# Six zero products and two of x as warm-up, key copies ahead of the splits of pair 2, first weight read earlier, in a decoder layer on eight cores

## The chip, the cores and the metric

The kernel runs on all eight NeuronCores of one Trainium2 chip, four to a die. Each core has TensorE (matrix products), ScalarE, VectorE, GpSimd and SyncE (which issues the transfers), a local memory SBUF and an accumulation memory PSUM of eight banks. Every core runs the same program on its own share of the work, without talking to the others. The metric is the device time of the slowest core in microseconds (us).

## What is computed

One decoder layer over 512 tokens of 1024 features, in float32:

```python
h = rmsnorm(x, pre_norm_g[layer])
proj = h @ w_in[layer]
...
kc = compress_blocks(apply_rope(kv(k_cmp), cos, sin), cmp_k_pos[layer], cmp_k_w1[layer], cmp_k_w2[layer])
vc = compress_blocks(kv(v_cmp), cmp_v_pos[layer], cmp_v_w1[layer], cmp_v_w2[layer])
o_cmp, o_slc = nsa_compressed_and_selected(qa, kc, vc, apply_rope(kv(k_slc), cos, sin), kv(v_slc))
o_win, _ = banded_attention(qa, apply_rope(kv(k_win), cos, sin), kv(v_win), SWA_WINDOW - 1)
...
o_b = dilated_mixture(apply_rope(heads(q_b), cos, sin), apply_rope(heads(k_b), cos, sin), heads(v_b))
...
mixed = jnp.concatenate([o_a * jax.nn.silu(z_a), o_b * jax.nn.silu(z_b)], axis=-1)
x = x + rmsnorm(mixed @ w_out[layer], post_norm_g[layer])
```

Mixer A has 8 query heads of 64 features over 2 key heads, with a compressed, a selected and a window branch and sigmoid gates; with 512 tokens all 8 blocks are selected. The compressed branch folds overlapping runs of 32 keys to one by a small network, which gives 31 compressed keys. Mixer B has 8 heads with three dilated windows, mixed by their denominators.

## The kernel before

Each core owns 64 queries and computes the keys and values that they need itself. x comes transposed, features on the 128 partitions, as 8 chunks of 512 tokens. A precise product is made of three on TensorE: every float32 operand is split into a high part, rounded to a shorter format (ScalarE, `split_high` for weights), and a low part, the rest (VectorE, `split_low`); `three`, `parts` and `first_chunk` multiply high by high, low by high and high by low.

The work is laid out in 16 periods and a last one. A period has one panel tile (`PANELS`: key and value panels of mixer A, 4 pairs, then `kb` and `vb` of mixer B, 4 tiles each), computed in two halves by `main_half(p, 0)` and `main_half(p, 1)`, and between the halves smaller pieces of work of the heads. TensorE runs its list in the order in which it is written at the end of the kernel; every other engine has its own written list, and they meet at semaphores. An engine handles its list in order, so an instruction that waits holds everything behind it. Weight tiles go through 14 buffers (`raw` and `late_raw`), filled by SyncE, which waits for the last user of a buffer ahead of each load.

The start: GpSimd clears `ones`, `eps` and the 128x128 tile `vbd` and then raises the semaphore `zeroed`; TensorE waits for it and runs `WARM_UP` = 5 products of `vbd` by `vbd` (all zeros) into a bank that is overwritten later (L798), waits for the first chunk of x, runs `WARM_DATA` = 3 products of x by x into the same bank (L801), and goes on with the first chunk of the real work (`first_chunk`: L1074, L1077 and L1080, four products each, once for the key and once for the value weights, 24 in all). It needs the high part of the first key weights, which VectorE makes (L631). Behind it come L827, L831 and L834 with the other weights and chunks.

Around period 9: ScalarE's list has `split_high(10)`, the high part of tile `kb` 2, then the two small copies of the compressed keys' high part `kbd_h` (L482), then `exps(0)` and `exps(1)`, the exponentials of the first two score tiles (L378), the exponentials of the compressed scores, `exps(2)`, `exps(3)`, and `read_weights(0)`, the copy of the first transposed weights out of PSUM bank 2 into `pt` (L385). VectorE's list has `split_low(10)` (L550), then the low part `kbd_l` (L705), then the masks and maxima of the scores (L591) and the products with the reciprocal denominators (`norm`, L602). TensorE has `main_half(9, 0)`, the compressed keys' product (L1023), `main_half(9, 1)`, the compressed scores (L805 to L807), `scores(0)` (L926), the query tiles `qb` (L872), `scores(1)`, `transposed(0)` (L956), `main_half(10, 0)` (L827, L831, L834), `transposed(1)`, `main_half(10, 1)`, `transposed(2)`. `transposed(n)` writes bank 2, so it waits until `read_weights(n - 1)` has emptied it; it also waits for the products of `norm(n // 2)`. `transposed(0)` is called transposition 0 below, and so on.

Of the kernel before, what the change touches and what calls it, by code (L numbers as in the profile page):

```python
# [8 lines left out]
ACT = mybir.ActivationFunctionType  # L9
# [6 lines left out]
P = 128  # L16
# [60 lines left out]
def fills(k):  # L77
# [4 lines left out]
START = [("x", 0), ("w", 0), ("w", 1), ("x", 1), ("s", 0), ("s", 1), ("xs", 0), ("x", 2), ("x", 3), ("s", 2), ("sq", 0),  # L82
         ("s", 3), ("xs", 2), ("x", 4), ("x", 5), ("s", 4), ("xs", 4), ("sq", 2), ("s", 5), ("angle", 0), ("x", 6), ("x", 7),
         ("s", 6), ("sin", 0), ("sq", 4), ("sq", 6), ("xs", 6)]
WARM_UP, WARM_DATA = 5, 3


SPLIT = ("k", "v", "kb", "vb")
# [17 lines left out]
def hymba_kernel(nc, x_first, x_singles, x_pairs, xo, posi, w_narrow, w_wide, w_gate, pos_k, pos_v, w2k_in, w2v_in, post_g,  # L106
                 consts, out):
    ctx = ExitStack()
    with ctx:
        def sb(name, shape, dt=F32):  # L110
            return ctx.enter_context(nc.sbuf_tensor(name, shape, dt))
# [70 lines left out]
        vbd = sb("vbd", [P, P])  # L182
# [6 lines left out]
        ang = sb("ang", [P, 6, NF])  # L189
        trn, red, tab = (sb(n, [P, 2, 6, NF]) for n in ("trn", "red", "tab"))  # L190

        ssq, ones, eps = sq[:, 2, :], sb("ones", [P, 1]), sb("eps", [P, 1])

        var, std, rn = sb("var_v", [P, 6]), sb("std_v", [P, 6]), sb("rn", [P, 6])
        rh, rg = sb("rh", [P, 1]), sb("rg", [P, 1])
# [150 lines left out]
        @block.gpsimd  # L346
        def _(pool):
            G = nc.gpsimd
            G.memset(ones[:, :], 1.0)
            G.memset(eps[:, :], EPS)  # L350
            G.memset(vbd[:, :], 0.0).then_inc(zeroed, 1)
            G.memset(h1vt[:, :, :, :], 0.0)
            G.memset(kbd_h[:, :], 0.0)
            G.memset(kbd_l[:, :], 0.0).then_inc(zeroed, 1)

        @block.scalar
        def _(act):
            A = nc.scalar
            act.wait_ge(zeroed, 1)
            A.activation(y_stat[:, 6:7], vbd[:, 0:1], ACT.Copy)  # L360

            def split_high(p):
                k = FIRST[p]
                loaded(act, k)
                if p >= WB:
                    act.wait_ge(w_used, FIRST[p - WB] + 1)
                c = columns(k)
                A.activation(r32(w_h[:, p % WB, c]), raw_tile(k)[:, c], ACT.Copy).then_inc(w_hi, 1)  # L368
# [51 lines left out]
            for job in START:  # L420
# [20 lines left out]
                x_loaded(act, c)  # L441
                A.activation(r32(x_h[:, c, :]), xraw[:, c, :], ACT.Copy, scale=gpre[:, c:c + 1]).then_inc(x_hi, 1)  # L442
            split_high(7)
            A.activation(y_stat[:, 7:8], eps[:, :], ACT.Sqrt)
            act.wait_ge(var_done, 1)
            A.activation(std[:, :], var[:, :], ACT.Sqrt).then_inc(std_done, 1)
# [22 lines left out]
            for p in range(9, 16):  # L469
                if p == 10:  # L470
                    read_aux("qb", stack[:, 1, :], rn[:, 5:6])
                if p == 12:
                    act.wait_ge(h1_tr, 1)
                    read_aux("w1v", h1_sb[:, :], 0.5)
                if p < 15:
                    split_high(p + 1)
                if p == 9:
                    act.wait_ge(c_mm, 1)
                    act.wait_ge(zeroed, 2)
                    for g in range(2):  # L480
                        rows = slice(HD * g, HD * g + HD)
                        last = A.activation(r32(kbd_h[rows, CP * g:CP * g + NB]), ps[rows, 2, NB * g:NB * g + NB], ACT.Copy)  # L482
                    last.then_inc(c_hi, 1)
                    exps(0)
                    exps(1)
                    act.wait_ge(cs_shift, 1)
                    A.activation(cs[:, :, :, :], cs[:, :, :, :], ACT.Exp, scale=SCALE).then_inc(cs_exp, 1)
                    exps(2)
                    exps(3)
                    read_weights(0)  # L490
                if p == 10:
                    read_weights(1)
                    read_weights(2)
                    exps(4)
                    exps(5)
                    read_weights(3)
                if p == 11:
                    act.wait_ge(q_tr, 2)
                    A.activation(qb_t[:, :, :].rearrange("p i s -> p (i s)"), ps[:, 2, 0:256], ACT.Copy).then_inc(qb_read, 1)
                    for t, r in enumerate(r_dilated):  # L500
                        panel_ready(act, 2, t)
                        A.activation(kb_sb[:, t, :], ps[:, 5 + t, :], ACT.Copy, scale=r).then_inc(kb_evac, 1)
                    read_weights(4)
                    exps(6)
                    exps(7)
                if p == 12:
                    read_weights(5)
                    read_dilated_keys(0)
                    read_dilated_keys(1)
                    read_weights(6)  # L510
                    h1_tanhs(1, 4)
                    read_dilated_keys(2)
                    read_dilated_keys(3)
                if p == 13:
                    read_weights(7)
                    for n in range(8, 12):
                        exps(n)
                    act.wait_ge(pct_tr, 1)
                    A.activation(pct[0:2 * CP, :], ps[0:2 * CP, 4, 0:256], ACT.Copy).then_inc(pct_read, 1)
                if p == 14:  # L520
                    act.wait_ge(co_mm, 1)
                    A.activation(oc[:, :], ps[:, 4, 0:256], ACT.Copy).then_inc(co_read, 1)
                    for n in range(8, 12):
                        read_weights(n)
                if p == 15:
                    dilated_values(2)
# [9 lines left out]
        def _(dve):  # L536
# [159 lines left out]
                                   ps[:, 2, 0:4 * NB], ALU.add, ALU.mult).then_inc(h1_done, 1)  # L696
            block_build(1, 3)
            for p in range(9, 16):
                if p < 15:
                    split_low(p + 1)  # L700
                if p == 9:
                    dve.wait_ge(c_hi, 1)
                    for g in range(2):
                        rows = slice(HD * g, HD * g + HD)
                        last = V.tensor_tensor(r32(kbd_l[rows, CP * g:CP * g + NB]), ps[rows, 2, NB * g:NB * g + NB],  # L705
                                               kbd_h[rows, CP * g:CP * g + NB], ALU.subtract)
                    last.then_inc(c_done, 1)
                    dve.wait_ge(m_load, 16)
                    mask(0)
                    mask(1)  # L710
                    dve.wait_ge(cs_mm, 1)
                    flat = cs[:, :, :, :].rearrange("p j g c -> p (j g) c")
                    link(V.tensor_tensor(flat, ps[:, 3, 0:4 * CP].rearrange("p (k c) -> p k c", k=4),
                                         cadd.unsqueeze(1).to_broadcast([P, 4, CP]), ALU.add))
                    link(V.tensor_reduce(cden[:, 0, :], flat, AX, ALU.max))
                    V.tensor_tensor(flat, flat, cden[:, 0, :].unsqueeze(2).to_broadcast([P, 4, CP]), ALU.subtract)\
                        .then_inc(cs_shift, 1)
                    norm(0)
                    mask(2)
                    mask(3)  # L720
                    norm(1)
# [70 lines left out]
        def _(pe):  # L792
# [2 lines left out]

            pe.wait_ge(zeroed, 1)
            for _ in range(WARM_UP):
                T.matmul(ps[:, 7, 0:P], vbd[:, :], vbd[:, :], start=True, stop=True)  # L798
            pe.wait_ge(x_load[0], 16)
            for _ in range(WARM_DATA):  # L800
                T.matmul(ps[:, 7, 0:P], xraw[:, 0, 0:P], xraw[:, 0, P:2 * P], start=True, stop=True)  # L801
# [251 lines left out]
            def norm_sum(n):  # L1053

                if n == 0:
                    pe.wait_ge(sq_summed, 1)
                c = KEYS + n
                if n < 5:
# [269 lines left out]
```

## Time and profile before

| | us |
|---|---|
| median of three runs | 136.21 |
| lowest | 135.25 |
| the profiled execution's own time | 135.96 |
| its span, slowest core (2) | 134.0 |
| spans of cores 0 to 7 | 131.8, 131.5, 134.0, 132.1, 131.6, 133.7, 132.1, 132.9 |
| TensorE busy, core 2 | 128.0 (96%) |
| VectorE, ScalarE busy | 67.1, 63.1 |

One of the three runs, of 154.58 us, was disturbed. The span is counted from the first to the last instruction of a core; the execution's own time has 1.96 us more. The chain that ended last is TensorE's for 91% of the span. In the rows, PE is TensorE's products, PEld its loads of stationary weights, DVE is VectorE, ACT is ScalarE, POOL is GpSimd. A float32 product that is not split is recorded as two instructions, so five warm-up products appear as ten. Ends of products are modelled, so their starts are the safer numbers.

### The profile page before, as it was taken

The page shows a single profiled execution, that of the slowest core. Times are in us where ns is not written, and L with a number is a line of the kernel's source. Part 1 is how long each engine was busy: PE and PEld are TensorE (multiplying, and loading weights), DVE is VectorE, ACT ScalarE, POOL GpSimd, SP SyncE. Part 2 cuts the span into 40 slices and gives each one's busy share as a digit, 9 for nine tenths or more (in the row PEclk, how much of TensorE's full clock was granted, in tenths as well). Part 3 has the DMA queues.
Part 4 walks back from the last instruction along what each step waited for, and adds up shares of the span by engine and source line. Part 5 has one row for each costly group of instructions (what it writes and reads, how often), then busy time and mean ns, then how long its engine had stood idle before and what let it go on. Part 6 is the DMA issues. An engine that isn't in the chain of part 4 may idle for free.

```text
span 134.0 us, 2257 instructions; the slowest of 8 cores (131.5 to 134.0 us)
## 1 busy us (share of the span) xinstructions
PE 128.0 (96%) x884; PEld 104.0 (78%) x884; DVE 67.1 (50%) x177; ACT 63.1 (47%) x123; POOL 0.8 (1%) x10
## 2 busy tenths in 40 slices
PE   6899999999999999999999999999999999999970
PEld 6799999999998776668886666686788667876840
DVE  0548690999136058035546746435936575140122
ACT  4348842977049163233314292454947545406030
POOL 2000000000000000000000000000000000000000
PEclk9999999999999999999999999999999999999998
DMA  3799899999999799999999999780000000003102
GB/s 100 207 292 329 264 333 295 325 341 333 332 317 297 243 300 311 323 319 307 356 352 352 333 338 330 196 319 6 0 0 0 5 0 0 2 0 88 73 0 78
DMA packets 9818, 28.13 MB, mean 210 GB/s; under 512 B 1488, under 2 KB 2768, under 8 KB 9808
## 3 DMA queue, kind: packets, MB, share of 16 engines
q1 hardware_dynamic: 9808, 27.99, 64.9%
q8 instruction: 7, 0.11, 0.4%
q14 instruction: 3, 0.02, 0.1%
HBM read 27.72 MB, written 0.26 MB: 209 GB/s over the span
## 4 chain that ended last, share of the span: by engine, by line
PE 91%; DMA 3%; ACT 2%; DVE 1%; DVEq 0%; issue 0%
PE ps L872 22%; PE ps L827 11%; PE ps L831 11%; PE ps L834 11%; PE ps L805 5%; PE ps L806 4%; PE ps L807 4%; PE ps L970 3%; PE ps L926 3%; PE ps L956 3%; DMA xin<-in_x_first 3%; PE ps L1074 2%; PE ps L1080 1%; PE ps L1077 1%; PE ps L801 1%; PE ps L937 1%
## 5 line engine op out<-in xcount | busy, mean ns | idle before, releaser
L550 DVE TENSOR_TENSOR w_l<-raw,w_h 128x1024 fp32r<-128x1024 f32 (+2 forms) x15 | 15.4, 1027 | 12.5 <-ACT w_h L368 12.4
L827 PE MATMUL ps<-w_h,x_h 128*128 128x384 f32 (+1 forms) x76 | 19.9, 377 | 0.0
L831 PE MATMUL ps<-w_h,x_l 128*128 128x384 f32 (+1 forms) x76 | 18.9, 364 | 0.0
L834 PE MATMUL ps<-w_l,x_h 128*128 128x384 f32 (+1 forms) x76 | 18.9, 364 | 0.0
L368 ACT ACTIVATE w_h<-raw 128x1024 fp32r<-128x1024 f32 (+2 forms) x15 | 13.5, 897 | 6.1 <-PE ps L834 5.3
L834 PEld LDWEIGHTS ps<-w_l,x_h 128*128 128x128 f32 x76 | 13.9, 189 | 1.5
L831 PEld LDWEIGHTS ps<-w_h,x_l 128*128 128x128 f32 x76 | 13.9, 189 | 1.5
L872 PE MATMUL ps<-raw,xs 128*64 128x256 f32 x128 | 14.7, 382 | 0.0
L827 PEld LDWEIGHTS ps<-w_h,x_h 128*128 128x128 f32 x76 | 13.1, 189 | 1.6 <-issue 1.0
L872 PEld LDWEIGHTS ps<-raw,xs 128*64 128x64 f32 x128 | 8.8, 137 | 4.8 <-issue 0.8
L805 PE MATMUL ps<-w_h,x_h 128*128 128x384 f32 (+1 forms) x28 | 10.6, 380 | 0.0
L806 PE MATMUL ps<-w_h,x_l 128*128 128x384 f32 (+1 forms) x28 | 10.1, 361 | 0.0
L807 PE MATMUL ps<-w_l,x_h 128*128 128x384 f32 (+1 forms) x28 | 10.1, 361 | 0.0
L378 ACT ACTIVATE prob<-prob,nmx 128x512 f32<-128x512 f32 x8 | 5.7, 715 | 7.7 <-DVE nmx L591 7.7
L385 ACT ACTIVATE pt<-ps 128x512 f32<-128x512 f32 x8 | 4.8, 598 | 8.3 <-PE ps L956 6.6
L591 DVE CUSTOM_DVE_ANT_0 prob<-ps,cst 128x512 f32<-128x512 f32 x8 | 5.2, 689 | 5.5 <-PE ps L926 5.5
L872 PE MATMUL ps<-raw,m_sum 128*64 128x256 f32 x64 | 7.3, 381 | 0.0
L442 ACT ACTIVATE x_h<-xin 128x512 fp32r<-128x512 f32 x8 | 5.6, 718 | 3.7 <-DMA xin<-in_x_first 1.9
L660 DVE SCALAR_TENSOR_TENSOR x_l<-xin,x_h 128x512 fp32r<-128x512 f32 x8 | 5.8, 748 | 1.8 <-ACT x_h L442 1.8
L872 PEld LDWEIGHTS ps<-raw,m_sum 128*64 128x64 f32 x64 | 4.5, 137 | 2.3 <-issue 0.4
L807 PEld LDWEIGHTS ps<-w_l,x_h 128*128 128x128 f32 x28 | 5.3, 189 | 0.5
L805 PEld LDWEIGHTS ps<-w_h,x_h 128*128 128x128 f32 x28 | 5.3, 189 | 0.4
(187 smaller groups left out, 180.1 us busy)
## 6 DMA issues: line engine op xcount, KB each, us to landing
raw<-in_w_wide SPq DMA_DIRECT2D x36, 512.0 KB, 11.4
raw<-in_w_narrow SPq DMA_DIRECT2D x6, 384.0 KB, 10.1
late_raw<-in_w_wide SPq DMA_DIRECT2D x4, 512.0 KB, 12.5
xin<-in_x_pairs SPq DMA_DIRECT2D x2, 512.0 KB, 10.3
raw<-in_w_narrow SPq DMA_DIRECT2D x4, 192.0 KB, 5.0
xin<-in_x_singles SPq DMA_DIRECT2D x3, 256.0 KB, 6.7
cst<-in_consts SPq DMA_DIRECT2D x1, 480.0 KB, 9.1
xin<-in_x_first SPq DMA_DIRECT2D x1, 260.0 KB, 3.4
```

Source lines behind the costliest of these rows:

```text
L368: A.activation(r32(w_h[:, p % WB, c]), raw_tile(k)[:, c], ACT.Copy).then_inc(w_hi, 1)
L378: A.activation(t, t, ACT.Exp, bias=nmx[:, n:n + 1], scale=-1.0, accum_out=den[:, n:n + 1]).then_inc(p_exp, 1)
L442: A.activation(r32(x_h[:, c, :]), xraw[:, c, :], ACT.Copy, scale=gpre[:, c:c + 1]).then_inc(x_hi, 1)
L550: V.tensor_tensor(r32(w_l[:, p % WB, c]), raw_tile(k)[:, c], w_h[:, p % WB, c], ALU.subtract)\
L660: V.scalar_tensor_tensor(r32(x_l[:, c, :]), xraw[:, c, :], gpre[:, c:c + 1], x_h[:, c, :], ALU.mult, ALU.subtract).then_inc(x_lo, 1)
L805: T.matmul(dst, r32(lh), r32(rh_), start=first, stop=False)
L806: T.matmul(dst, r32(ll), r32(rh_), start=False, stop=False)
L807: return T.matmul(dst, r32(lh), r32(rl), start=False, stop=last)
L827: T.matmul(banks[t], r32(x_h[:, c, tokens]), r32(wh), start=c == 0, stop=False)
L831: T.matmul(banks[t], r32(x_l[:, c, tokens]), r32(wh), start=False, stop=False)
L834: last = T.matmul(banks[t], r32(x_h[:, c, tokens]), r32(wl), start=False, stop=False)
L872: return T.matmul(dst[half, :], lhs, rhs, start=first, stop=last)
```

## The change

The warm-up has six zero products, and both operands are one cleared column, `zero`, read 128 times over, in place of the tile `vbd`; that column is the first that GpSimd clears, and `zeroed` is raised behind it, once more behind `vbd` and once more at the end. The users of the other cleared tiles wait for the higher counts. The products of x by x are two. In period 9 the copies of the compressed keys come ahead of the splits of weight tile 10 (`kb`, pair 2 of the chunks), on ScalarE and on VectorE, and `read_weights(0)` comes ahead of `exps(2)` and `exps(3)`.

```diff
--- before.py
+++ after.py
@@ -82,7 +82,7 @@
 START = [("x", 0), ("w", 0), ("w", 1), ("x", 1), ("s", 0), ("s", 1), ("xs", 0), ("x", 2), ("x", 3), ("s", 2), ("sq", 0),
          ("s", 3), ("xs", 2), ("x", 4), ("x", 5), ("s", 4), ("xs", 4), ("sq", 2), ("s", 5), ("angle", 0), ("x", 6), ("x", 7),
          ("s", 6), ("sin", 0), ("sq", 4), ("sq", 6), ("xs", 6)]
-WARM_UP, WARM_DATA = 5, 3
+WARM_UP, WARM_DATA = 6, 2
 
 
 SPLIT = ("k", "v", "kb", "vb")
@@ -189,7 +189,7 @@
         ang = sb("ang", [P, 6, NF])
         trn, red, tab = (sb(n, [P, 2, 6, NF]) for n in ("trn", "red", "tab"))
 
-        ssq, ones, eps = sq[:, 2, :], sb("ones", [P, 1]), sb("eps", [P, 1])
+        ssq, ones, eps, zero = sq[:, 2, :], sb("ones", [P, 1]), sb("eps", [P, 1]), sb("zero", [P, 1])
 
         var, std, rn = sb("var_v", [P, 6]), sb("std_v", [P, 6]), sb("rn", [P, 6])
         rh, rg = sb("rh", [P, 1]), sb("rg", [P, 1])
@@ -346,6 +346,7 @@
         @block.gpsimd
         def _(pool):
             G = nc.gpsimd
+            G.memset(zero[:, :], 0.0).then_inc(zeroed, 1)
             G.memset(ones[:, :], 1.0)
             G.memset(eps[:, :], EPS)
             G.memset(vbd[:, :], 0.0).then_inc(zeroed, 1)
@@ -357,7 +358,7 @@
         def _(act):
             A = nc.scalar
             act.wait_ge(zeroed, 1)
-            A.activation(y_stat[:, 6:7], vbd[:, 0:1], ACT.Copy)
+            A.activation(y_stat[:, 6:7], zero[:, :], ACT.Copy)
 
             def split_high(p):
                 k = FIRST[p]
@@ -441,6 +442,7 @@
                 x_loaded(act, c)
                 A.activation(r32(x_h[:, c, :]), xraw[:, c, :], ACT.Copy, scale=gpre[:, c:c + 1]).then_inc(x_hi, 1)
             split_high(7)
+            act.wait_ge(zeroed, 2)
             A.activation(y_stat[:, 7:8], eps[:, :], ACT.Sqrt)
             act.wait_ge(var_done, 1)
             A.activation(std[:, :], var[:, :], ACT.Sqrt).then_inc(std_done, 1)
@@ -472,22 +474,23 @@
                 if p == 12:
                     act.wait_ge(h1_tr, 1)
                     read_aux("w1v", h1_sb[:, :], 0.5)
-                if p < 15:
+                if p < 15 and p != 9:
                     split_high(p + 1)
                 if p == 9:
                     act.wait_ge(c_mm, 1)
-                    act.wait_ge(zeroed, 2)
+                    act.wait_ge(zeroed, 3)
                     for g in range(2):
                         rows = slice(HD * g, HD * g + HD)
                         last = A.activation(r32(kbd_h[rows, CP * g:CP * g + NB]), ps[rows, 2, NB * g:NB * g + NB], ACT.Copy)
                     last.then_inc(c_hi, 1)
+                    split_high(10)
                     exps(0)
                     exps(1)
                     act.wait_ge(cs_shift, 1)
                     A.activation(cs[:, :, :, :], cs[:, :, :, :], ACT.Exp, scale=SCALE).then_inc(cs_exp, 1)
+                    read_weights(0)
                     exps(2)
                     exps(3)
-                    read_weights(0)
                 if p == 10:
                     read_weights(1)
                     read_weights(2)
@@ -696,7 +699,7 @@
                                    ps[:, 2, 0:4 * NB], ALU.add, ALU.mult).then_inc(h1_done, 1)
             block_build(1, 3)
             for p in range(9, 16):
-                if p < 15:
+                if p < 15 and p != 9:
                     split_low(p + 1)
                 if p == 9:
                     dve.wait_ge(c_hi, 1)
@@ -705,6 +708,7 @@
                         last = V.tensor_tensor(r32(kbd_l[rows, CP * g:CP * g + NB]), ps[rows, 2, NB * g:NB * g + NB],
                                                kbd_h[rows, CP * g:CP * g + NB], ALU.subtract)
                     last.then_inc(c_done, 1)
+                    split_low(10)
                     dve.wait_ge(m_load, 16)
                     mask(0)
                     mask(1)
@@ -795,7 +799,8 @@
 
             pe.wait_ge(zeroed, 1)
             for _ in range(WARM_UP):
-                T.matmul(ps[:, 7, 0:P], vbd[:, :], vbd[:, :], start=True, stop=True)
+                T.matmul(ps[:, 7, 0:P], zero[:, 0:1].to_broadcast([P, P]), zero[:, 0:1].to_broadcast([P, P]), start=True,
+                         stop=True)
             pe.wait_ge(x_load[0], 16)
             for _ in range(WARM_DATA):
                 T.matmul(ps[:, 7, 0:P], xraw[:, 0, 0:P], xraw[:, 0, P:2 * P], start=True, stop=True)
@@ -1053,6 +1058,7 @@
             def norm_sum(n):
 
                 if n == 0:
+                    pe.wait_ge(zeroed, 2)
                     pe.wait_ge(sq_summed, 1)
                 c = KEYS + n
                 if n < 5:
```

TensorE's list from its start, before:

```order
L791 UNCONDITIONAL_BRANCH
L798 MATMUL ps<-vbd 128x128 x5
L801 MATMUL ps<-xin 128x128 x3
L1074 MATMUL ps<-w_h,x_h 128x384 x4
L1077 MATMUL ps<-w_h,x_l 128x384 x4
```

TensorE's list from its start, after the change (line numbers have moved by up to six):

```order
L795 UNCONDITIONAL_BRANCH
L802 MATMUL ps<-zero 128x128 x6
L806 MATMUL ps<-xin 128x128 x2
L1080 MATMUL ps<-w_h,x_h 128x384 x4
L1083 MATMUL ps<-w_h,x_l 128x384 x4
```

One product has moved from x to the zeros; the rest is as it was. ScalarE's list around period 9, before (`w_h` is the high part of a weight tile, `prob` the scores, `cs` the compressed scores, `pt` the transposed weights):

```order
L418 ACTIVATE h_tanh<-ps 128x124
L368 ACTIVATE w_h<-raw 128x1024
L482 ACTIVATE kbd_h<-ps 64x31 x2
L378 ACTIVATE prob,den<-prob,nmx 128x512 x2
L487 ACTIVATE cs<-cs 128x128
L378 ACTIVATE prob,den<-prob,nmx 128x512 x2
L385 ACTIVATE pt<-ps 128x512
L373 ACTIVATE stack<-ps,rn 128x256
```

The same place of ScalarE's list after the change:

```order
L419 ACTIVATE h_tanh<-ps 128x124
L484 ACTIVATE kbd_h<-ps 64x31 x2
L369 ACTIVATE w_h<-raw 128x1024
L379 ACTIVATE prob,den<-prob,nmx 128x512 x2
L490 ACTIVATE cs<-cs 128x128
L386 ACTIVATE pt<-ps 128x512
L379 ACTIVATE prob,den<-prob,nmx 128x512 x2
L374 ACTIVATE stack<-ps,rn 128x256
```

The two key copies have moved ahead of the split, and the copy to `pt` ahead of the second pair of exponentials. On VectorE the low part `kbd_l` has moved ahead of the low split in the same way.

## Rows read from the trace of the kernel before

**Rows 1.** TensorE's waits, core 2: line <- releaser: us total, times, longest

```profile
PE ps L798 <- POOL vbd L351: 1.1, 1, 1.1
PE ps L801 <- DMA xin<-in_x_first: 0.6, 1, 0.6
PE ps L956 <- ACT pt L385: 0.3, 1, 0.3
PE ps L1214 <- ACT y_sq_out L531: 0.3, 1, 0.3
```

**Rows 2.** Stretch table, core 2: engines' busy us, granted clock, DMA share, GB/s

```profile
14.00:76.00 62.00, 62.00 (x451) 52.43 (x450) 33.45 (x86) 28.59 (x54) 0.00 (x0) 1.00 0.98 317
```

**Rows 3.** Spans and mean granted clock of four cores

```profile
core 1: 131.5 us, clock 0.999
core 2: 134.0 us, clock 0.997
...
core 5: 133.7 us, clock 0.993
core 6: 132.1 us, clock 1.000
```

**Rows 4.** Timeline, core 2's start: start us, us, instruction, [idle before <-releaser]

```profile
0.74 0.10 POOL L349 MEMSET ones<- 128x1 f32 x1 [0.29 <-POOLq L1320]
...
1.06 2.50 PE L798 MATMUL ps<-vbd 128*128 128x128 f32 x10 [1.06 <-POOL vbd L351]
...
4.14 1.65 PE L801 MATMUL ps<-xin 128*128 128x128 f32 x6 [0.57 <-DMA xin<-in_x_first]
...
4.63 0.36 DVE L631 CAST w_h<-raw 128x384 fp32r<-128x384 f32 x1 [4.63 <-DMA raw<-in_w_narrow]
...
5.44 1.63 PE L1074 MATMUL ps<-w_h,x_h 128*128 128x384 f32 x4
...
11.87 0.86 PE L827 MATMUL ps<-w_h,x_h 128*128 128x384 f32 x4
```

**Rows 5.** Chain that ended last, core 2: start us, us, what

```profile
7.07 1.28 PE ps L1077 x4
...
12.72 0.69 PE ps L831 x4
```

**Rows 6.** Timeline, core 5, start

```profile
4.07 1.65 PE L801 MATMUL ps<-xin 128*128 128x128 f32 x6 [0.51 <-DMA xin<-in_x_first]
...
6.10 1.65 PE L1074 MATMUL ps<-w_h,x_h 128*128 128x384 f32 x4 [0.38 <-DVE w_h L631]
...
11.68 0.86 PE L827 MATMUL ps<-w_h,x_h 128*128 128x384 f32 x4
```

**Rows 7.** Timeline, core 6, first products of x

```profile
4.00 1.65 PE L801 MATMUL ps<-xin 128*128 128x128 f32 x6 [0.44 <-DMA xin<-in_x_first]
```

**Rows 8.** Timeline, core 2, around the first read of transposed weights

```profile
75.60 0.66 PE L956 MATMUL ps<-cst,prob 128*128 128x128 f32 x4
...
76.43 0.72 ACT L378 ACTIVATE prob<-prob,nmx 128x512 f32<-128x512 f32 x1 [2.61 <-DVE nmx L591]
...
77.49 0.86 PE L834 MATMUL ps<-w_l,x_h 128*128 128x512 f32 x3
...
77.98 0.60 ACT L385 ACTIVATE pt<-ps 128x512 f32<-128x512 f32 x1
...
78.39 0.88 DVE L602 TENSOR_SCALAR prob<-prob,rw 128x512 f32<-128x512 f32 x2
...
78.63 0.66 PE L956 MATMUL ps<-cst,prob 128*128 128x128 f32 x4 [0.29 <-ACT pt L385]
...
80.52 0.86 PE L834 MATMUL ps<-w_l,x_h 128*128 128x512 f32 x3
...
81.22 0.60 PE L956 MATMUL ps<-cst,prob 128*128 128x128 f32 x4
```

**Rows 9.** Timeline, core 2, low split of pair 2

```profile
66.89 1.23 DVE L550 TENSOR_TENSOR w_l<-raw,w_h 128x1024 fp32r<-128x1024 f32 x1
```

## The prediction

> **What bounds the kernel now.** I read the waits of TensorE first. In the profiled execution, on the slowest core (2), it names only four: for the cleared tile before the first warm-up product, for x (0.6 us), for one copy of weights out of PSUM (0.3 us), and 0.3 us at the tail [rows 1]. The table by stretches says the same: TensorE is busy 62.00 of 62.00 us from 14 to 76, while DMA is at 0.98 of its engines and still nobody on TensorE waits for it [rows 2]. So from the 14th microsecond on the span is TensorE's own work in its own order plus one hole of 0.3 us. Only two things can shorten it: a shorter start, and that hole.
>
> The start decides which core is slowest. The spans run from 131.5 us (core 1) to 134.0 (core 2) [rows 3]. The first chunk of x is 24 products of 384 columns; the next line, L827, starts at 11.68 on core 5 and 11.87 on core 2 [rows 4, 6]. Span less that start is 133.7 - 11.68 = 122.02 and 134.0 - 11.87 = 122.13 us. Since TensorE is full behind it, what separates the cores happens before L827, and a forecast of a core is the start of L827 plus about 122.1; core 1 must have entered it near 9.4.
>
> What separates them is TensorE's clock. Four products of 384 columns took 1.28 us (0.32 each, the rate of 1.2 GHz) at 7.07 us on core 2, and 0.69 (0.173 each, near that of 2.4 GHz) at 12.72 [rows 5]. The granted clock in the table of stretches is 1.00 from 14 us on; before, the spacing must be read. 24 products need 24 x 0.173 = 4.15 us at the higher level and 0.147 more for each one at the lower. Core 2 needed 11.87 - 5.44 = 6.43 us, so 15 to 16 ran at the lower level and the clock rose near 10.4. Core 5: 11.68 - 6.10 = 5.58, some 10 slow, a rise near 9.2. Core 6 started its products 1.30 behind its first data product, at 5.30, and by its span passed into L827 near 132.1 - 122.1 = 10.0: about 4 slow, a rise near 6.6. Against this stands the hole between the zero products and the first product of x: 0.44 us on core 6, 0.51 on core 5, 0.57 on core 2 [rows 4, 6, 7]. The wider the hole, the later the rise; between 0.44 and 0.51 lies a large step.
>
> **The change, part by part.**
>
> Start of the warm-up. The first product started at 1.06, just behind the clearing of a 128x128 tile. It will wait for the clearing of one column, which comes first. The clearing of one column, now of another, is the engine's first there, at 0.74 for 0.10 us; with some 0.05 behind it the products start near 0.90, 0.16 earlier [rows 4]. Bounds: nothing, and 0.32 (TensorE leaves the opening barrier then too).
>
> Six instead of five. Five took 2.50 us and three of x 1.65 [rows 4], so one takes (2.50 - 1.65)/2 = 0.425. Six end at 0.90 + 2.50 + 0.43 = 3.83. x lets the data products start at 4.14 on core 2, so the hole there shrinks from 0.57 to 0.31, on core 5 from 0.51 to 0.24, on core 6 to 0.17: all below the 0.44 with which core 6 still rose near 6.6. From start to start six take 2.55, so x would have to be there before 3.45 for them to push it back. That both operands come from one repeated column is not in the trace. I take it as free, since a read of 128 columns stays 128 columns; were it slower by half, six would end near 5.1 and push core 2 by one microsecond, which is the upper bound of this term.
>
> Two products of x instead of three. They leave 0.43 us earlier. On core 2 the first real product then waits for the copy of the first key weights, done at 4.63 + 0.36 = 4.99, and starts at 5.05 instead of 5.44 [rows 4]. Core 5 already waited 0.38 for this copy and will still start at 6.10: nothing gained, and the hole behind the data products grows from 0.38 to 0.81 [rows 6].
>
> Sum for core 2: start 5.05, 24 x 0.173 = 4.15, about 4 slow as on core 6, 4 x 0.147 = 0.59: L827 at 9.8 instead of 11.87. Core 5, if its clock is up by 6.10: 10.25; with 4 slow 10.84. So the slowest core enters L827 between 10.25 and 10.84 rather than at 11.87. I take 10.5, near the middle, since core 5's wider second hole speaks for some slow products. Gain 1.4.
>
> First weight read moved up. On ScalarE the copy of pair 0's transposed weights stood behind two exponentials. Transposition 0 was done at 75.60 + 0.66 = 76.26; the exponentials ran from 76.43 and the copy 77.98 to 78.58; TensorE then started transposition 1 at 78.63 [rows 8]. Unblocked, transposition 2 started 81.22 - 80.52 = 0.70 behind the start of its last weight group L834; transposition 1 would start at 77.49 + 0.70 = 78.19. Gain 0.44 us. What it costs: the exponentials start at 76.30 + 0.60 = 76.90 instead of 76.43, 0.47 late, and end at 78.45. The norm products (until 79.27 before) end at 79.74; transposition 2 needs them at 81.22 - 0.44 = 80.78 at the earliest, so about 1.0 remains. The next copy on ScalarE stands behind the same work as before and comes some 0.1 earlier, which leaves it about 0.3 ahead of TensorE. Behind it no wait is left until the tail [rows 1], so the 0.44 reaches the end.
>
> Key copies ahead of the splits of pair 2. TensorE waits for neither copy now, being full from 14 to 76 us [rows 2], so there is nothing to gain. The splits come behind them: the low split ended at 66.89 + 1.23 = 68.12 [rows 9], and the products that want it come right behind transposition 0, near 76. It is moved behind two small key copies and a high split about as long as itself that first waits for the key products, so by some 2 us. The load that takes over the freed buffer stands on SyncE behind four that wait for the query tiles, whose products stand behind scores 0, later than the low split even then; it does not move. Zero, with some 6 us of cover; without cover the splits would cost about 2.4, twice the low one.
>
> Two extra waits (square root on ScalarE, norm products on TensorE) ask for columns cleared some 30 us earlier. Zero; bound 0.3, the size of the shortest wait in [rows 1].
>
> Sum: 134.0 - 1.4 - 0.44 = 132.2 us of span. This execution's own time was 135.96, 1.96 more, so 134.1. The median of the runs shown is 136.21, 0.25 above this execution, with a lowest of 135.25.
>
> **Rivals.**
>
> The holes do not set the clock. Then the slowest core still rises near 10.4: start 5.05, 5.35/0.32 = 17 slow, L827 at 5.05 + 4.15 + 17 x 0.147 = 11.7, span 134.0 - 0.17 - 0.44 = 133.4, time 135.4. For it: I have one execution, and cores 5 and 6 differ by 0.07 in the hole and by 2.6 us in the rise; against it, the three cores read stand in the order of their holes. 24%. The Trainium skill ("TensorE: Matmul & The Clock Gate", Part 1, "What's actually happening") says that the number of slow products changes from run to run with where the kernel's start happens to fall and is not to be fitted. By that rule the trace's scatter is chance, which is this rival; the trace agrees so far as the rise does scatter, from 6.6 to 10.4.
>
> The hole moves behind the data products (the other side). Where the first key weights come late, two data products leave 0.81 us idle, more than the 0.57 with which core 2 stayed slow longest. With all 24 slow core 5 enters L827 at 6.10 + 7.68 = 13.78: span 133.7 + 2.10 - 0.44 = 135.4, time 137.3, slower by 1%. With a rise near 10.4, 13 slow: 12.2, span 133.7 + 0.5 - 0.44 = 133.8, time 135.7. It decides from where the copy ends more than about 0.5 behind the data products; of the cores read one in three is there. Against it: the zero products run closer to x than before, so the clock may already be up when this hole comes. 16%.
>
> The middle gives nothing, something else holding transposition 1 (0.44 back: 134.5), together with a full start gain: 8%, inside my main case's range.
>
> All goes best: every core enters L827 by the 10.0 of core 6, 122.1 + 10.0 - 0.44 = 131.7, time 133.6; at the least by core 1's 9.4, 131.1, time 133.0. 20%.
>
> **How the numbers follow.** The forecast as worked out has 32%, its own range 133.7 to 134.8; the rest as above. The time is 134.1; the range 133.0 to 135.7 leaves out part of the hole-behind rival and little below it. 2%, about what a measurement of this kernel can tell from no change, is 133.2 from this execution's time and 133.5 from the median: only the best case reaches it, by the median nearly all of it: 0.18. Slower by over 2% is above 138.7, past the worst sum: 0.02. Within 2%: 0.80.
>
> **What would show it.** After: zero products from 0.9 to 3.8; holes ahead of x of 0.3 or less; no core with more than 6 slow products in its first chunk unless its key weights came late; L827 at 10.8 or earlier; the wait of L956 for the copy of pt gone from TensorE's waits, with the stretch from 14 to 120 us all busy. I would be wrong if L827 on some core still starts past 11.5, if zero products have longer spacing than 0.425, or if transposition 2 now waits for ScalarE or VectorE.

## The result, and the profile after

| | before | after |
|---|---|---|
| median of 20 executions, us | 135.84 | 134.63 |
| lowest | 135.07 | 133.65 |
| the profiled execution's own time | 135.96 | 134.59 |
| its span, slowest core | 134.0 (core 2) | 132.6 (core 5) |
| TensorE's share of the chain that ended last | 91% | 93% |

The ratio is 0.9912, with a 95% interval from 0.9889 to 0.9936: 1.2 us less, within 2%. In many executions of the experiments two or more neighbouring cores ran at a granted clock near 0.82 and took some 150 us, so the ratios and the whole times of the experiments are those of executions without such cores and within 1.5% of the fastest of the same kernel, and the core spans are those of the other cores, called clean cores below.

The spans of after, with the columns of [rows 3]:

```profile
core 0: 132.3 us, clock 1.000
core 1: 131.0 us, clock 0.990
core 2: 131.6 us, clock 1.000
core 3: 131.4 us, clock 0.989
core 4: 131.8 us, clock 0.993
core 5: 132.6 us, clock 0.996
core 6: 131.8 us, clock 1.000
core 7: 132.0 us, clock 0.996
```

They lie within 1.6 us of each other, against 2.5 before. TensorE's waits on core 5, which answer to [rows 1]:

```profile
PE ps L802 <- POOL zero L349: 0.9, 1, 0.9
PE ps L806 <- DMA xin<-in_x_first: 0.6, 1, 0.6
PE ps L1220 <- ACT y_sq_out L534: 0.3, 1, 0.3
```

The wait of the transposition for the copy `pt` is gone; the hole ahead of x is not. The stretches, with the columns of [rows 2]:

```profile
14.00:76.00 62.00, 62.00 (x450) 52.31 (x450) 34.77 (x89) 29.44 (x57) 0.00 (x0) 1.00 0.99 325
76.00:84.00 8.00, 8.00 (x56) 5.81 (x56) 4.75 (x17) 5.39 (x13) 0.00 (x0) 1.00 0.89 297
84.00:120.00 36.00, 36.00 (x218) 26.95 (x216) 19.09 (x56) 18.02 (x38) 0.00 (x0) 1.00 0.15 46
```

From 14 to 120 us TensorE has no hole on this core. On core 0 it has one of 0.38 us, at 14.87, for the high part of a weight tile, which no core of before had:

```profile
PE ps L832 <- ACT w_h L369: 0.4, 1, 0.4
```

The start of core 5 after, beside [rows 4, 6]:

```profile
0.73 0.10 POOL L349 MEMSET zero<- 128x1 f32 x1 [0.29 <-POOLq L1326]
...
0.89 2.93 PE L802 MATMUL ps<-zero 128*128 128x128 f32 x12 [0.89 <-POOL zero L349]
...
4.42 1.22 PE L806 MATMUL ps<-xin 128*128 128x128 f32 x4 [0.60 <-DMA xin<-in_x_first]
...
5.29 1.63 PE L1080 MATMUL ps<-w_h,x_h 128*128 128x384 f32 x4
...
11.04 0.86 PE L832 MATMUL ps<-w_h,x_h 128*128 128x384 f32 x4
```

The zeros start at 0.89 and end at 3.82. x came late on this core, at 4.42. The second line of the chunks (L832, before L827) starts at 11.04, 0.83 earlier than on core 2 before. Span less this start is 132.6 - 11.04 = 121.56, where it was 122.13: the other 0.57. Period 9 of the same core, beside [rows 8]:

```profile
74.78 0.66 PE L961 MATMUL ps<-cst,prob 128*128 128x128 f32 x4
...
75.47 0.60 ACT L386 ACTIVATE pt<-ps 128x512 f32<-128x512 f32 x1 [2.46 <-PE ps L961]
...
75.96 0.71 ACT L379 ACTIVATE prob<-prob,nmx 128x512 f32<-128x512 f32 x1
...
76.67 0.86 PE L839 MATMUL ps<-w_l,x_h 128*128 128x512 f32 x3
...
77.37 0.60 PE L961 MATMUL ps<-cst,prob 128*128 128x128 f32 x4
...
77.90 0.88 DVE L605 TENSOR_SCALAR prob<-prob,rw 128x512 f32<-128x512 f32 x2
...
79.20 0.86 PE L839 MATMUL ps<-w_l,x_h 128*128 128x512 f32 x3
...
79.90 0.60 PE L961 MATMUL ps<-cst,prob 128*128 128x128 f32 x4
```

The copy now runs ahead of the exponentials. Transposition 1 starts 77.37 - 76.67 = 0.70 behind the last weight group, and 2.59 behind transposition 0, where it was 78.63 - 75.60 = 3.03: 0.44 less. The norm products end at 78.78, 1.12 ahead of the transposition that needs them.

### The profile page after: what moved, and what is told of

It is laid out like the page before. It is cut to its first block, busy times and chain, and to the rows that moved or that the text cites. A ratio compares the mean times of both kernels' runs of the same rounds, so it can differ in the third digit from the quotient of the medians.

```text
span 132.6 us, 2259 instructions; the slowest of 8 cores (131.0 to 132.6 us)
## 1 busy us (share of the span) xinstructions
PE 127.1 (96%) x884; PEld 103.3 (78%) x884; DVE 67.3 (51%) x177; ACT 63.0 (48%) x123; POOL 0.8 (1%) x11
## 4 chain that ended last, share of the span: by engine, by line
PE 93%; DMA 3%; ACT 1%; DVE 0%; DVEq 0%; issue 0%
PE ps L877 22%; PE ps L832 12%; PE ps L836 12%; PE ps L839 12%; PE ps L810 5%; PE ps L811 4%; PE ps L812 4%; PE ps L961 3%; PE ps L975 3%; DMA xin<-in_x_first 3%; PE ps L931 3%; PE ps L1083 1%; PE ps L1080 1%; PE ps L1086 1%; PE ps L942 1%; PE ps L965 1%
## 5 line engine op out<-in xcount | busy, mean ns | idle before, releaser
L832 PE MATMUL ps<-w_h,x_h 128*128 128x384 f32 (+1 forms) x76 | 19.9, 377 | 0.0
L369 ACT ACTIVATE w_h<-raw 128x1024 fp32r<-128x1024 f32 (+2 forms) x15 | 13.5, 898 | 4.2 <-PE ps L839 3.4
L832 PEld LDWEIGHTS ps<-w_h,x_h 128*128 128x128 f32 x76 | 13.1, 189 | 1.6 <-issue 1.0
## 6 DMA issues: line engine op xcount, KB each, us to landing
xin<-in_x_pairs SPq DMA_DIRECT2D x2, 512.0 KB, 10.8
```

The costliest lines, as they stand in the source:

```text
L832: T.matmul(banks[t], r32(x_h[:, c, tokens]), r32(wh), start=c == 0, stop=False)
```

## The experiments

Two theories of the start. H: a hole in the warm-up delays the rise of TensorE's clock. C: the rise falls by chance. Two theories of the key copies. Z, the prediction's: their order is worth nothing. K, formed after the second experiment: a late weight tile holds them. Each row "before" ran on one chip with the kernels below it, up to the next such row; the three groups are called sets. The second-to-last column gives the share of clean cores above 133 us, the last the median whole time.

| kernel (zeros, x products; period 9) | clean cores | median span | over 133 us | whole time (executions) |
|---|---|---|---|---|
| before (5, 3; old) | 102 | 132.6 | 25% | 135.36 (5) |
| e1_middle (5, 3; new) | 52 | 132.0 | 6% | 134.12 (3) |
| e2_warm (6, 2; old) | 40 | 132.5 | 28% | none |
| e3_hole (3, 2; new) | 96 | 132.4 | 14% | 135.15 (12) |
| e4_nine_zero (9, 0; new) | 28 | 131.8 | 0% | none |
| before | 78 | 132.6 | 17% | 135.25 (2) |
| e6_after (6, 2; new) | 62 | 131.7 | 5% | 134.62 (2) |
| e5_no_key_move (6, 2; only the read moved) | 22 | 132.0 | 9% | none |
| e8_no_read_move (6, 2; only the keys moved) | 38 | 132.3 | 16% | none |
| e7_nine_zero (9, 0; new) | 26 | 131.7 | 4% | none |
| before | 180 | 132.8 | 42% | 136.19 (10) |
| e9_eight_zero (8, 0; new) | 48 | 131.9 | 10% | 134.89 (6) |
| e10_two_x (0, 2; new) | 96 | 132.55 | 23% | 135.13 (12) |
| e12_no_key_move (as e5_no_key_move) | 94 | 132.6 | 29% | 136.06 (9) |
| e11_after (6, 2; new) | 46 | 131.9 | 13% | 135.17 (4) |

**The parts apart.** First the order of period 9 alone, with the old warm-up (VectorE's lists moved alike):

```diff
+                    split_high(10)
                     exps(0)
                     exps(1)
                     act.wait_ge(cs_shift, 1)
                     A.activation(cs[:, :, :, :], cs[:, :, :, :], ACT.Exp, scale=SCALE).then_inc(cs_exp, 1)
+                    read_weights(0)
                     exps(2)
                     exps(3)
-                    read_weights(0)
```

> Only the new order of period 9, the warm-up as before. Both theories on the start (H: a hole in the warm-up delays the rise of TensorE's clock; C: the rise falls by chance whatever the holes) expect the same here: TensorE's 0.3 us wait of L956 for the copy to pt gone on every core, span less the start of L827 down by 0.44 us from 122.0 to 122.1 to 121.6, and the time down by 0.44 us, a ratio of 0.997. If the ratio is 1.000 with the wait gone, something later takes it back; if it is 0.991, the whole result comes from here.

Ratio 0.9884, from 0.9801 to 0.9967; the median clean core went from 132.6 to 132.0. In its profile no core waits for `pt`, and span less the second line's start is 121.46 to 121.85 us, against 121.98 to 122.24 before. The whole gain of the change is inside this interval, without its warm-up. The 1.2 us between the whole times (135.36 and 134.12) are more than the 0.44 expected, and rest on three executions; the 0.6 us between the median clean cores is the safer number. What the new warm-up adds on top of this order was not measured on one chip. Then the warm-up alone:

```diff
-WARM_UP, WARM_DATA = 5, 3
+WARM_UP, WARM_DATA = 6, 2
...
-                T.matmul(ps[:, 7, 0:P], vbd[:, :], vbd[:, :], start=True, stop=True)
+                T.matmul(ps[:, 7, 0:P], zero[:, 0:1].to_broadcast([P, P]), zero[:, 0:1].to_broadcast([P, P]), start=True,
+                         stop=True)
```

> Only the new warm-up (six zero products of one column, two of x), the order of period 9 as before. Theory H expects fewer cores with a late rise and the slowest core earlier: 0.8 us less than before (the 1.2 measured less 0.44), a ratio of 0.994. Theory C expects only the 0.4 us earlier start of the first real product at the lower clock, worth 0.2: a ratio of 0.9985. Span less the start of L827's counterpart stays at 122.0 to 122.1.

There is no whole time of this kernel, so the times that H and C expected could not be compared. The median clean core took 132.5 us, 0.1 less than before. One reason is a wait that before's profile does not have, here on core 7:

```profile
PE ps L808 <- DVE kbd_l L707: 0.8, 1, 0.8
```

and the timeline of that core ahead of it (ACT L369 is the high split of weight tile 10, ACT L484 and DVE L707 the key copies):

```profile
65.39 1.06 ACT L369 ACTIVATE w_h<-raw 128x1024 fp32r<-128x1024 f32 x1 [2.75 <-DMA raw<-in_w_wide]
...
66.35 0.38 ACT L484 ACTIVATE kbd_h<-ps 64x31 fp32r<-64x31 f32 x2
66.48 1.23 DVE L552 TENSOR_TENSOR w_l<-raw,w_h 128x1024 fp32r<-128x1024 f32 x1 [1.89 <-ACT w_h L369]
...
67.74 0.39 DVE L707 TENSOR_TENSOR kbd_l<-ps,kbd_h 64x31 fp32r<-64x31 f32 x2
...
68.18 0.30 PE L808 MATMUL ps<-kbd_h,qt_h 128*128 128x64 f32 x1 [0.76 <-DVE kbd_l L707]
```

ScalarE stood 2.75 us for the tile's transfer, and the small copies that TensorE needs stood behind it. Core 0 waited 0.4 us in the same way. That is theory K.

**The key copies.** The kernel after with the splits ahead again:

```diff
-                if p < 15 and p != 9:
+                if p < 15:
                     split_high(p + 1)
...
-                    split_high(10)
```

> The kernel after the change with the splits of weight tile 10 ahead of the compressed key copies again, all else kept. Theory Z, of my prediction: the order of the copies and splits is worth nothing, since TensorE has cover for several microseconds; then the core spans equal those of the kernel after (median 131.7 us) and no core waits for kbd_l. Theory K: on cores that start early the weight tile's DMA is late, the high split waits for it and holds the key copies behind it; then TensorE waits for kbd_l on some cores, 0.4 to 0.8 us, the median core span rises by 0.2 to 0.5 us, and the time by 0.2 to 0.5, to about 135.0.

> The kernel after the change with the splits of weight tile 10 ahead of the key copies again, as once before, where no execution was wholly undisturbed and the core spans had a median of 132.0 us against 131.7. Theory K (a late weight tile holds the key copies and then TensorE on some cores): median core span 131.9 to 132.1 us, time 0.2 to 0.4 us above the unaltered kernel after the change. Theory Z (worth nothing): 131.7 us and the same time.

The first time the profile has no wait for `kbd_l` on its four clean cores, and the median span is 0.3 us over that of the kernel after beside it, on 22 cores: too few to decide. The second time, where transfers came later, it is plain. The waits of cores 3, 5 and 6 are 1.0, 0.9 and 0.9 us, and their spans less the second line's start are 122.6 to 122.8, against 121.5 to 121.9 on the other five. Core 3:

```profile
PE ps L808 <- DVE kbd_l L707: 1.0, 1, 1.0
```

```profile
66.90 1.06 ACT L369 ACTIVATE w_h<-raw 128x1024 fp32r<-128x1024 f32 x1 [2.96 <-DMA raw<-in_w_wide]
...
67.87 0.38 ACT L484 ACTIVATE kbd_h<-ps 64x31 fp32r<-64x31 f32 x2
...
69.25 0.39 DVE L707 TENSOR_TENSOR kbd_l<-ps,kbd_h 64x31 fp32r<-64x31 f32 x2
...
69.69 0.30 PE L808 MATMUL ps<-kbd_h,qt_h 128*128 128x64 f32 x1 [0.97 <-DVE kbd_l L707]
```

Its ratio to before is 0.9977 (0.9910 to 1.0044); the unaltered kernel beside it:

> The kernel after the change once more, unaltered, beside the other kernels of this set. Both theories: 134.6 us (134.2 to 135.0) and a median core span of 131.7 us, one in ten over 132.5.

0.9881 (0.9787 to 0.9975), 135.17 against 136.06 us, and the median clean core 0.7 us shorter. No profiled core of any kernel with the keys ahead waits for `kbd_l`. Theory Z falls: the order is worth nothing where transfers are in time, and about 0.9 us of a core's span where they are not. The two intervals of the whole time overlap, so the 0.9 us between the kernels rests on the clean cores and on the waits. The expected 134.6 us was missed by all kernels of this set; the kernel before was slower too, and transfers came later: TensorE's waits for the value weights reach 1.9 us here, and 1.2 at most in the first two sets.

**The first weight read.** The other kernel after:

```diff
-                    read_weights(0)
                     exps(2)
                     exps(3)
+                    read_weights(0)
```

> The kernel after the change with the copy of the first transposed weights behind exps(2) and exps(3) again, all else kept. By the prediction's step, transposition 1 waits again for the copy of pt, 0.3 us idle in TensorE's waits on every core, span less the start of the second line of chunks is 122.0 us rather than 121.5, and the time is 0.4 to 0.5 us more than that of the kernel after. If the wait is hidden by another one behind it, the spans are those of the kernel after.

> The kernel after the change once more, unaltered, as the common measure for the kernels beside it on the same chip. Both theories: about 134.6 us (134.2 to 135.0), 0.991 of the kernel before; core spans with a median near 131.7 us and about one in ten over 132.5.

0.6 us between their median clean cores (132.3 and 131.7). The wait is back on all six clean cores; core 4:

```profile
PE ps L961 <- ACT pt L386: 0.3, 1, 0.3
```

Span less the second line's start is 122.03 to 122.49, against 121.50 to 121.69 on the clean cores of the kernel after beside it. In the first profile of the kernel after it was 121.51 to 122.13, the last on the core with the hole at 14.87; some 0.3 us of the scatter has no wait to explain it. The step stands, at its size or slightly above.

**The hole.** The kernel after with three zero products, so that the hole ahead of x is 0.9 to 1.4 us on every core:

```diff
-WARM_UP, WARM_DATA = 6, 2
+WARM_UP, WARM_DATA = 3, 2
```

> The changed kernel with three zero products instead of six, so TensorE idles from about 2.5 us until x is there: a hole of 1.1 to 1.9 us on every core, nothing else changed. Theory H expects every core to stay at the lower clock longer: no rise before about 6.5 us, most of the first 24 products slow on most cores, spans of the eight cores about 1 us longer in the middle (132.5 to 133) and the time about 135.8, near 1 us above the changed kernel's 134.6. Theory C expects the same times as the changed kernel, 134.6.

Ratio 0.9965 (0.9934 to 0.9996), and 135.15 us, between the 134.6 of C and the 135.8 of H. I count slow products in the timelines: a row of four takes 0.86 us where all run at the higher level, and 0.147 more for each slow one. Here 6.5 to 17.6 of 24 were slow, 8 or more on seven of eight cores. Its worst core:

```profile
3.90 1.22 PE L806 MATMUL ps<-xin 128*128 128x128 f32 x4 [1.37 <-DMA xin<-in_x_first]
5.69 1.65 PE L1080 MATMUL ps<-w_h,x_h 128*128 128x384 f32 x4 [0.56 <-DVE w_h L634]
7.13 1.48 PE L1083 MATMUL ps<-w_h,x_l 128*128 128x384 f32 x4
8.41 1.48 PE L1086 MATMUL ps<-w_l,x_h 128*128 128x384 f32 x4
9.69 1.48 PE L1080 MATMUL ps<-w_h,x_h 128*128 128x384 f32 x4
```

Next no zeros at all (WARM_UP, WARM_DATA = 0, 2):

> The kernel after the change with no zero product at all: TensorE does nothing until x arrives at about 3.7 us, then two products of x and the real work. It tells what the zeros in the third experiment (three of them, then a hole of 0.9 to 1.4 us: 6 to 18 slow products, median core span 132.4 us) were still worth. Theory H in its strict form (what was done ahead of a hole of a microsecond counts for nothing): the same 6 to 18 slow products and a median core span of 132.4. If the work done before the hole counts as well: 15 to 24 slow products, median core span 133.2 to 134.2 us, time 135.5 to 136.5. Theory C in its strict form (neither hole nor amount matters): median 131.7.

6.7 to 15.3 slow, median clean core 132.55: as with three zeros and a hole. So zeros ahead of a microsecond of idleness were worth nothing that eight cores each can show, H's strict form. The whole time says more. With no zeros it is 135.13 us (ratio 0.9916, 0.9877 to 0.9955), and with all six, on the same chip, 135.17: the zeros move the median core by 0.65 us and nothing that shows in the slowest of eight. Then warm-ups without a hole, nine and eight zero products and none of x:

> The changed kernel with nine zero products and none of x, so that TensorE is without a hole from 0.9 to about 5.1 us whenever x comes, and the first real product starts at 4.9 to 5.1 or when the key weights are there. Theory H expects no late rise on cores whose key weights are in time, and none or a small hole on the others: times at or below the changed kernel's, 134.0 to 134.4, with fewer executions above 135. Theory C expects 134.6 to 134.8, since the cores with early x start later by up to 0.5 us.

> The kernel after the change with nine zero products and none of x, so that there is no hole between zeros and x; the earlier run of this had no undisturbed execution. Theory H (a hole in the warm-up delays the clock's rise): no core over 132.5 us, time 134.0 to 134.2 us, 0.2 to 0.6 under the kernel after. Theory C (the rise falls by chance, whatever the hole): about one core in ten over 132.5 us as in the kernel after, and 134.6 us.

> The kernel after the change with eight zero products and none of x: as many warm-up products as before, but none of them waits for x, so there is no hole on any core and the zeros end near 4.7 us. Theory H (a hole in the warm-up delays the clock's rise): no core has more than 9 of its 24 first products at the lower clock in the profile, core spans with a median of 131.6 to 131.7 us and under 3% of them above 132.5, time 133.8 to 134.1 us. Theory C (the rise falls by chance, whatever the hole): one core in ten above 132.5 us, time 134.6 us as after the change.

At most 6.5 slow on any of these 24 cores. The times do not follow as H expected. One of the 26 clean cores of the repetition is over 133 us (133.6), and eight zeros took 134.89, in the slower set, with a ratio of 0.9880 (0.9802 to 0.9958), the same as the unaltered kernel beside it. What limits now is seen on its core 5:

```profile
4.53 1.62 PE L1080 MATMUL ps<-w_h,x_h 128*128 128x384 f32 x4
...
8.39 0.97 PE L1080 MATMUL ps<-w_h,x_h 128*128 128x384 f32 x4 [0.83 <-ACT w_h L428]
```

The second half of the first chunk needs the value weights (L428 splits them), which land when they land. None of these versions beats the kernel after by more than its interval.

**All 96 profiled cores with eight or nine warm-up products**, those of before, of after and of the ten experiments that have so many: with no hole ahead of x (or none possible) 3 of 74 cores had 8 or more slow products; with a hole of 0.19 to 0.34 us 2 of 12; with 0.39 to 0.60 us 4 of 10. On clean cores alone these are 3 of 58, 2 of 10 and 4 of 8. These short holes were not set by an edit, they are there where x came late, and the groups were formed afterwards; the only holes that an experiment made were of 0.9 us and more, and it took away three zero products as well. So that a short hole is the cause is likely and not shown. At the most it raises the odds, and it sets nothing: core 3 of the second experiment had 13.8 slow products with no hole, core 5 of e6_after 0.7 with 0.52 us.

## Why the prediction was right, and where it was not

The time was forecast at 134.1 and is 134.63 (profiled 134.59), inside the likeliest case's own range. Of the sum, the start gave 0.57 less than forecast and the rest of the span 0.13 more; and a term that I put at zero is not zero. Four of the signs named beforehand did not come on every core: holes ahead of x of 0.3 or less (0.34 and 0.60 on cores 6 and 5), no core above 6 slow products (7.5, 8.6 and 9.8 on cores 0, 4 and 5), the second line at 10.8 or earlier (11.04 on core 5), and no hole from 14 to 120 us (0.38 on core 0). That the time came out close is in part luck, as the next paragraphs show.

**Zero products.** Start near 0.90 and end at 3.83: 0.89 and 3.82. The repeated column costs nothing, 0.425 us a product as foreseen. Only the bound for x was off: it was to be pushed back where it is there before 3.45, but four cores of after, whose TensorE has no hole, start it at 3.61, and none with six zeros starts it before 3.60.

**x and the key weights at their old times.** I held the arrival of x fixed for each core (0.24 us of hole left on core 5), and that of the key weights, which were to hold core 5 until 6.10; it started at 5.29 and no core of this profile waited for them. The arrival of x varies from execution to execution: 3.61 or earlier to 4.42 over the cores of one profile, and core 5 has a hole of 0.60. Cores were compared as if each had its own arrival, and one execution cannot show that.

**Start gain 1.4 us: the mis-sized term.** Measured 0.83 between the slowest cores (11.87 to 11.04, predicted 10.5). That is a comparison of two worst cores. Over all profiled cores, 16 with the old warm-up and 56 with the new, the first real product starts at 5.19 and 4.83 in the mean, the last slow one ends at 7.33 in both, and the second line starts at 10.27 and 10.02. On the 44 clean cores among the 56 these are 4.82, 7.49 and 10.12. So the smaller holes did not bring the mean rise forward; what fell is the share of cores with 8 or more slow products, from 4 of 16 to 5 of 56. What was gained is 0.36 us of start, and it shrinks to 0.25 (0.14 on the clean cores): what starts earlier starts at the lower level, and 23 of the 56 cores, against 2 of the 16, then wait for the value weights or the split behind them, up to 1.92 us.

The failed step is "about 4 slow as on core 6": a rise read on one core of one execution was taken for what any core with a small hole would get. Core 4 of after has no hole and 8.6 slow products. The 0.83 came from the draw of two executions; with the old warm-up and the new order the whole time was as low (134.12 on three executions), and in the third set the zeros show no gain in it. The rival "the holes do not set the clock" was right for the mean, and H at most for the odds of a bad core. That the number scatters from run to run is what the rule of the Trainium skill cited there says ("TensorE: Matmul & The Clock Gate", Part 1, "What's actually happening"). The traces agree, with 0.5 to 13.8 slow products on cores without a hole; but the third experiment, with all its cores at 6.5 or more, shows that it is not chance alone.

**The hole moves behind the data products.** Eight profiled cores had 0.45 to 1.35 us idle there, in kernels with six, eight or nine zeros, and none had more than 1.5 slow products. The longest, core 6 of e8_no_read_move:

```profile
3.81 0.87 PE L806 MATMUL ps<-xin 128*128 128x128 f32 x4
6.03 0.96 PE L1080 MATMUL ps<-w_h,x_h 128*128 128x384 f32 x4 [1.35 <-DVE w_h L634]
```

A hole behind an unbroken warm-up cost itself and nothing more. Holes of 0.34 to 0.37 us there, on three cores of e9_eight_zero, went with 1.4 to 5.9 slow products. None of these cores had a hole ahead of x as well; core 5 of before and core 6 of e3_hole had both, of at least 0.38 us each, and 8.5 and 17.6 slow products. With a warm-up that has no hole ahead of x the rival of the other side is out.

**First weight read, 0.44.** Measured 0.44 between the two transpositions, to the hundredth, and 0.6 between the median clean cores of the kernels with and without it. It reaches the end.

**Key copies, zero.** The failed step is "TensorE waits for neither copy now, being full from 14 to 76 us [rows 2], so there is nothing to gain", with a cover of 6 us for the splits. I read the slowest core's stretch, and the slack of the splits. The slack of the copies was in the trace as well, on core 1, the earliest core of before:

```profile
63.68 1.06 ACT L368 ACTIVATE w_h<-raw 128x1024 fp32r<-128x1024 f32 x1 [1.28 <-DMA raw<-in_w_wide]
...
66.03 0.39 DVE L705 TENSOR_TENSOR kbd_l<-ps,kbd_h 64x31 fp32r<-64x31 f32 x2
...
67.02 0.19 PE L805 MATMUL ps<-kbd_h,qt_h 128*128 128x64 f32 x1
```

They ended at 66.42, 0.6 us ahead of their use, behind a split that already waited 1.28 us for its transfer. An earlier start or a later transfer can use this up. On the five cores that waited (0 and 7 of e2_warm, 3, 5 and 6 of e12_no_key_move) it was the transfer: the split started at 65.06 to 66.90, 1.4 to 3.2 us later than here, and TensorE was due at 67.42 to 68.72, no earlier than the 67.02 here. That the earlier start used up the cover was not seen, and why the tile landed later was not tested. In the profile of before no core waits for the copies, so for this execution the error was small; in the third set it was some 0.9 us.

**The two extra waits, zero.** No profiled core waits for a cleared column there. But at the norm products TensorE waited for VectorE's sum of squares in e11_after, 0.3 us on core 1 and, on core 6:

```profile
PE ps L1066 <- DVE sq L665: 0.6, 1, 0.6
```

None of the 16 profiled cores with the old warm-up has this wait, nor the one at L832 (L827 there). What TensorE gains at the start it can lose again at such places; which of it is due to the change was not tested.

## What to carry to other kernels

Read the slack of an order on every core, not on the slowest alone, and leave room for a transfer that comes later in another execution: here the same tile came up to 3.2 us later than in the profile that I read. Do not read a law of the clock's rise from the three cores of one execution; count cores over many, price a shorter start by its mean, and look whether the slowest of the eight follows. A small copy that the bound engine needs shouldn't stand behind an instruction that waits for a transfer, even where no wait shows today.

## What the runs showed of the hardware

Both operands of a float32 product may be one column read 128 times over, at no cost: 12 recorded instructions in 2.93 us (0.89 to 3.82), as for the cleared tile.

The granted clock in the table of stretches reads 1.00 also where the spacing is that of 1.2 GHz, as on core 6 of e3_hole, whose rows of 1.48 us are shown above:

```profile
5.00:11.00 6.00, 5.44 (x18) 5.32 (x18) 4.32 (x9) 2.91 (x5) 0.00 (x0) 1.00 0.98 288
```

The spacing of products is the safer view of a start. And transfers that were late at the start were late 60 us on: cores 3, 5 and 6 of e12_no_key_move waited 1.92, 1.38 and 1.10 us for the value weights between 7 and 9 us, and they are the three on which the key copies came late at 66 to 69 us. Core 1, with 1.55, is the exception, so this is a tendency and was not tested.
